# Mixture-of-experts layer of a decoder step: one-hot gather and scatter matmuls replaced by indirect DMA through DRAM, gate and up in steps of 512 columns

### What does this kernel compute?

```python
def moe_swiglu(h, router_w, w_gate, w_up, w_down):
    logits = (h @ router_w).astype(jnp.float32)
    top_val, top_idx = lax.top_k(logits, TOP_K)
    gates = jax.nn.softmax(top_val, axis=-1)
    combine = jnp.sum(jax.nn.one_hot(top_idx, N_EXPERTS, dtype=jnp.float32) * gates[..., None], axis=-2)
    y = jnp.zeros_like(h)
    for e in range(N_EXPERTS):
        y = y + combine[..., e:e + 1] * swiglu(h, w_gate[e], w_up[e], w_down[e])
    return y
```

### What was edited?

Rows travel through two DRAM buffers, `moe_rows_in` (XS, 13 x 128 rows of 1024) and `moe_rows_out` (YS, 12 x 128 rows).

- The router works on the raw residual: the gain is folded into the router's weights (`RW`), and the inverse norm, which doesn't alter which logits are largest, is applied per token when the rows are turned (`turn_rows`, `rows_hx`); the sum of squares is made by ScalarE while it reads the turned rows. The norm pass over `XT` and its matmuls with a mean matrix go.
- VectorE computes for each token and each of its two experts the row of the buffer (`DX`). GpSimd issues six indirect DMAs (two for each of three token tiles) that write the rows there. SyncE reads the 128 rows of an item with one plain DMA into `XG` (512 KB), TensorE turns them with 8 transposes (`turn_in`, in step 4 of the item before), ScalarE and VectorE split them (`copy_in`, `low_in`).
- `one_hot`, `gather`, `scatter` and the additions to `XT` in the loop go. An item's result goes to `moe_rows_out` with one plain DMA of 512 KB in the next item. After the last, GpSimd issues six indirect DMAs that fetch two rows for each token, and VectorE combines them with the gates and the turned residual into the output (`YO`).
- The buffers' 17 tiles that may be read unwritten are filled with zeros by SyncE's queue during the dense feed-forward stage, 512 KB each.
- Steps are 512 columns wide (FW): 7 steps, each with two gate pieces, two up pieces and two down pieces of 1 MB. A gate or up piece is 4 blocks of 128 rows by 512 columns in place of 8 by 256, so its rows in DRAM are 2 KB long and not 1 KB. Gate has bank 2, up bank 3, the transposes bank 6, without a second bank in turn. Down of step f - 1 follows up of step f.

The diff, cut:

```diff
+FW = 512
+MSTEPS = FE // FW
+MHID = 4 * MSTEPS
+MDN = 2 * MSTEPS
+MCH = MHID + MDN
...
+        XS = nc.dram_tensor("moe_rows_in", [TI_N * P, D], F32).ap()
+        YS = nc.dram_tensor("moe_rows_out", [MAXI * P, D], F32).ap()
+        FILLS = [(XS, i) for i in range(TI_N)] + [(YS, i) for i in range(E, MAXI)]
+        N_FILL = 16 * len(FILLS)
...
+            ORDER += [("gate", f, 0), ("gate", f, 1), ("up", f, 0), ("up", f, 1)]
+            ORDER += [("down", f - 1, 0), ("down", f - 1, 1)] if f >= 1 else []
+        ORDER += [("down", MSTEPS - 1, 0), ("down", MSTEPS - 1, 1)]
         PLACE = {key: c for c, key in enumerate(ORDER)}
+        X_FIRST = MRING + WRING - 1
+        X_NEXT = 24
+        Y_BACK = 12
...
+                if f == 3:
+                    sp.wait_ge(s_zt, 1)
+                if f >= 3:
+                    for rows, i in FILLS[3 * (f - 3):3 * (f - 2)]:
+                        sp.dma_start(rows[i * P:(i + 1) * P, :].rearrange("p (a n) -> p a n", n=512),
+                                     ZT[:, :].rearrange("p (o n) -> p o n", o=1).to_broadcast([P, 2, 512]))\
+                            .then_inc(s_yst, 16)
...
+            def rows_in(tile, after):
+
+                sp.wait_ge(*after)
+                sp.dma_start(XG[:, :], XS[tile * P:(tile + 1) * P, :] if isinstance(tile, int) else
+                             XS[bass.ds(tile * P, P), :]).then_inc(s_xl, 16)
+
+            def rows_out(tile, done):
+
+                sp.wait_ge(s_yee, tile * 2 + 4)
+                sp.dma_start(YS[bass.ds(tile * P, P), :], YE[:, :]).then_inc(done, 16)
...
+                    if isinstance(it, int) and c == X_FIRST:
+                        rows_in(0, (s_rows, 16 * 2 * NT))
+                    if not isinstance(it, int) and c == Y_BACK:
+                        rows_out(it - 1, s_yst)
+                    if c == X_NEXT:
+                        rows_in(it + 1, (s_xtp, it + 1))
...
+            pool.wait_ge(s_yst, N_FILL)
+            pool.wait_ge(s_dest, 1)
+            for t in range(NT):
+                pool.wait_ge(s_hx, 2 * (t + 1))
+                for c in range(2):
+                    pool.indirect_dma_start(XS, bass.IndirectOffsetOnAxis(ap=DX[0:TOK[t], c * NT + t:c * NT + t + 1],
+                                                                          axis=0),
+                                            HX[0:TOK[t], t, :], None).then_inc(s_rows, 16)
+            pool.wait_ge(s_ylast, 16)
+            for t in range(NT):
+                for c in range(2):
+                    pool.indirect_dma_start(GY[0:TOK[t], c, t, :], None, YS,
+                                            bass.IndirectOffsetOnAxis(ap=DX[0:TOK[t], c * NT + t:c * NT + t + 1],
+                                                                      axis=0)).then_inc(s_gy[t], 16)
...
+            def turn_rows(half):
+
+                for t in range(NT):
+                    for k in range(4):
+                        last = turn(PB[4 * (1 - half) + t][0:TOK[t], k * P:(k + 1) * P],
+                                    XT[:, 4 * half + k, t * P:t * P + TOK[t]], ident)
+                    last.then_inc(s_ht2, 1)
+
+            def router(half):
+
+                for k in range(4 * half, 4 * half + 4):
+                    last = mm(PB[7][0:E, 0:T], RW[:, k * E:(k + 1) * E], XT[:, k, :], start=(k == 0), stop=(k == DK - 1))
+                if half == 1:
+                    last.then_inc(s_lf, 1)
+
+            pe.wait_ge(s_xt, DK * 3 + 4)
+            turn_rows(0)
+            pe.wait_ge(s_zero, 4)
+            router(0)
+            pe.wait_ge(s_xt, DK * 4)
+            turn_rows(1)
+            router(1)
...
-            def gather(it, part):
-
-                if part == 0:
-                    pe.wait_ge(s_oh, it + 1)
-                for half in range(2):
-                    for k in range(4):
-                        at = (4 * half + k) * P
-                        for t in range(NT):
-                            last = mm(PB[2 * part + half][:, k * P:(k + 1) * P],
-                                      (HXH, HXL)[part][0:TOK[t], t, at:at + P],
-                                      OH[0:TOK[t], t, :], start=(t == 0), stop=(t == NT - 1))
-                    last.then_inc(s_ga, 1)
-
-            def scatter(it, ks):
-
-                pe.wait_ge(s_yee, it * 2 + 2)
-                pe.wait_ge(s_ot, it + 1)
-                pe.wait_ge(s_xe, it * 4 + 2)
-                for k in ks:
-                    if k >= 4:
-                        pe.wait_ge(s_add, it * DK + k - 3)
-                    mm(PB[SCATTER[k % 4]][:, 0:T], YE[:, k * P:(k + 1) * P], OT[:, :], start=True, stop=True)\
...
+            def turn_in(it):
+
+                pe.wait_ge(s_xl, it * 16 + 16)
+                for k in range(DK):
+                    last = turn(PB[k // 4][:, (k % 4) * P:(k % 4 + 1) * P], XG[:, k * P:(k + 1) * P], ident)
+                last.then_inc(s_xtp, 1)
...
+                    hidden("gate", f)
                     if f >= 1:
                         turn_hidden(f - 1)
-                    if f >= 2:
-                        project_down(f - 2)
-                gather(it + 1, 0)
-                turn_hidden(MSTEPS - 1)
-                gather(it + 1, 1)
-                project_down(MSTEPS - 2)
-                project_down(MSTEPS - 1)
-            scatter(n_items, range(DK))
-
-            pe.wait_ge(s_add, n_items * DK + DK)
+                    hidden("up", f)
+                    if f == 4:
+                        turn_in(it + 1)
+                    if f >= 1:
+                        project_down(f - 1, 0)
+                        if f == MSTEPS - 1:
+                            turn_hidden(f)
+                        project_down(f - 1, 1)
+                project_down(MSTEPS - 1, 0)
+                project_down(MSTEPS - 1, 1)
...
+                for c, (kind, f, half) in enumerate(ORDER):
+                    if c + WRING < MCH:
+                        high_moe(it, c + WRING)
+                    if kind == "gate" and half == 1:
+                        act.wait_ge(s_mm, it * MHID + 4 * f + 2)
+                        if f >= 2:
+                            act.wait_ge(s_ac, it * MSTEPS + f - 1)
+                        func(SI[:, f % 2, :], PB[2][:, :], ACT.Silu).then_inc(s_si, 1)
+                        if f >= 1:
+                            turned(f - 1)
+                    if (kind, f, half) == ("up", MSTEPS - 1, 1):
+                        act.wait_ge(s_mm, it * MHID + MHID)
+                        copy_in(it + 1)
+                    if (kind, f, half) == ("down", MSTEPS - 2, 0):
+                        turned(MSTEPS - 1)
...
+            def low_in(it):
+                for i in range(2):
+                    dve.wait_ge(s_xeh, it * 2 + i + 1)
+                    V.tensor_tensor(XEL[:, 4 * i:4 * i + 4, :], PB[i][:, :].rearrange("p (k n) -> p k n", n=P),
+                                    full(XEH[:, 4 * i:4 * i + 4, :]), ALU.subtract).then_inc(s_xel, 1)
...
+                def gated(f):
                     dve.wait_ge(s_si, it * MSTEPS + f + 1)
+                    dve.wait_ge(s_mm, it * MHID + 4 * f + 4)
                     if f >= 2:
                         dve.wait_ge(s_at, it * MSTEPS + f - 1)
-                    V.tensor_tensor(AC[:, f % 2, :], SI[:, f % 2, :], PB[2 + f % 2][:, IC:2 * IC], ALU.mult)\
-                        .then_inc(s_ac, 1)
-                    if f <= 1:
-                        for k in range(4 * f, 4 * f + 4):
-                            dve.wait_ge(s_sca, it * DK + k + 1)
-                            V.tensor_tensor(XT[:, k, :], XT[:, k, :], PB[SCATTER[k % 4]][:, 0:T], ALU.add)\
-                                .then_inc(s_add, 1)
-                    if f == 1:
-                        dve.wait_ge(s_oht, it + 1)
-                        V.tensor_copy(OT[:, :], PB[7][:, 0:T]).then_inc(s_ot, 1)
-                    if f == 6:
-                        one_hot(it + 1)
-                    if f >= 1:
+                    V.tensor_tensor(AC[:, f % 2, :], SI[:, f % 2, :], PB[3][:, :], ALU.mult).then_inc(s_ac, 1)
+
+                for c, (kind, f, half) in enumerate(ORDER):
+                    if (kind, f, half) == ("up", MSTEPS - 1, 1):
+                        gated(f)
+                    if c + WRING < MCH:
+                        low_moe(it, c + WRING)
+                    if kind == "up" and half == 1:
+                        if f < MSTEPS - 1:
+                            gated(f)
+                        else:
+                            low_in(it + 1)
+                    if kind == "gate" and half == 1 and f >= 1:
                         turned(f - 1)
-                    if f >= 2:
-                        n = min(PLACE[("down", f - 2)] + WRING, MCH - 1)
-                        for c in range(done, n + 1):
-                            low_moe(it, c)
-                        done = max(done, n + 1)
-                turned(MSTEPS - 1)
```

(8 more changed lines are left out.)

367 lines of the change are left out of this document (146 added, 221 removed).

### What did one profiled run look like?

One profiled execution on the slowest core, in us unless ns is written; L12 is line 12 of the kernel. 1 busy time (PEld: TensorE's weight loads), 2 busy tenths in 40 slices (PEclk: granted clock), 3 DMA queues, 4 the chain that ended last, 5 costly groups with the idle time before them and its releaser, 6 DMA issues.

```text
span 1988.3 us, 31639 instructions
## 1 busy us (share of the span) xinstructions
PE 1864.5 (94%) x12527; PEld 1720.8 (87%) x12527; DVE 1337.7 (67%) x1340; ACT 1080.2 (54%) x1049; POOL 57.6 (3%) x80
## 2 busy tenths in 40 slices
PE   5986999998998879799999999999999999999998
PEld 4964999998998779599899899899898898898997
DVE  3876255539642563589588598587686796895883
ACT  3425244433431562377567576576675675775773
POOL 2022000000010000000000000000000000000000
PEclk9987799999976989699899899899898998998998
DMA  7514255555563136199799799699699798997991
GB/s 237 174 49 145 64 185 177 179 181 188 186 220 117 54 107 211 64 330 357 245 337 359 235 338 366 212 353 361 220 358 312 255 355 282 308 353 267 316 364 42
DMA packets 342918, 470.29 MB, mean 237 GB/s; under 512 B 7881, under 2 KB 294729, under 8 KB 342520
## 3 DMA queue, kind: packets, MB, share of 16 engines
q1 hardware_dynamic: 334704, 438.84, 65.4%
q0 software_dynamic: 8080, 29.39, 4.5%
HBM read 456.53 MB, written 12.15 MB: 236 GB/s over the span
## 4 chain that ended last, share of the span: by engine, by line
PE 85%; DVE 9%; ACT 3%; issue 2%; DMA 1%; SPq 0%; ACTq 0%; DVEq 0%
PE bank L554 23%; PE bank L555 22%; PE bank L556 22%; PE bank L968 6%; PE bank L834 2%; DVE WL L1365 2%; PE bank L981 2%; PE bank L1010 1%; PE bank L772 1%; DVE even_CA L1424 1%; ACT WH L1067 1%; PE bank L669 1%; DVE RS L1439 1%; DMA R<-in_param 1%; DVE RS L1609 1%
## 5 line engine op out<-in xcount | busy, mean ns | idle before, releaser
L554 PE MATMUL bank<-WH,moe_XEH 128*128 128x256 f32 x1792 | 505.4, 282 | 14.2 <-issue 13.5
L1728 DVE TENSOR_TENSOR WL<-moe_MORE,WH 128x2048 fp32r<-128x2048 f32 x192 | 439.4, 2292 | 106.7 <-ACT WH L1281 102.4
L555 PE MATMUL bank<-WL,moe_XEH 128*128 128x256 f32 x1792 | 502.7, 281 | 0.0
L556 PE MATMUL bank<-WH,moe_XEL 128*128 128x256 f32 x1792 | 502.0, 280 | 0.0
L1281 ACT ACTIVATE WH<-moe_MORE 128x2048 fp32r<-128x2048 f32 x192 | 369.2, 1923 | 165.4 <-PE bank L556 165.2
L1728 DVE TENSOR_TENSOR WL<-ring,WH 128x2048 fp32r<-128x2048 f32 x144 | 330.0, 2292 | 119.9 <-ACT WH L1281 118.1
L554 PEld LDWEIGHTS bank<-WH,moe_XEH 128*128 128x128 f32 x1792 | 338.8, 189 | 19.8 <-issue 14.9
L555 PEld LDWEIGHTS bank<-WL,moe_XEH 128*128 128x128 f32 x1792 | 338.8, 189 | 4.7
L1281 ACT ACTIVATE WH<-ring 128x2048 fp32r<-128x2048 f32 x144 | 276.3, 1918 | 120.5 <-PE bank L556 120.5
L556 PEld LDWEIGHTS bank<-WH,moe_XEL 128*128 128x128 f32 x1792 | 338.9, 189 | 0.0
L554 PE MATMUL bank<-HH,WH 128*128 128x264 f32 x960 | 282.6, 294 | 19.3 <-DVE HL L1383 18.2
(11 more groups left out here) (317 smaller groups left out, 2241.1 us busy)
## 6 DMA issues: line engine op xcount, KB each, us to landing
moe_MORE<-in_moe_w_up SPq DMA_DIRECT2D x72, 1024.0 KB, 7.3
moe_MORE<-in_moe_w_gate SPq DMA_DIRECT2D x64, 1024.0 KB, 7.2
ring<-in_moe_w_down SPq DMA_DIRECT2D x56, 1024.0 KB, 7.1
moe_MORE<-in_moe_w_down SPq DMA_DIRECT2D x56, 1024.0 KB, 6.7
ring<-in_moe_w_gate SPq DMA_DIRECT2D x48, 1024.0 KB, 6.3
ring<-in_moe_w_up SPq DMA_DIRECT2D x40, 1024.0 KB, 7.1
ring<-in_w_in_odd SPq DMA_DIRECT2D x24, 1024.0 KB, 5.2
ring<-in_ffn_w_gate SPq DMA_DIRECT2D x11, 1024.0 KB, 5.3
```

The source lines that it names most:

```text
L554: mm(out, lh, rh, start=start, stop=False)
L555: mm(out, lh, rl, start=False, stop=False)
L556: return mm(out, ll, rh, start=False, stop=stop)
L1728: V.tensor_tensor(WL[:, q % WRING, :], chunk(q), full(WH[:, q % WRING, :]), ALU.subtract)\
```

### How fast was the old version?

| | |
|---|---|
| median of 3 runs | 1990.79 us (1987.89 to 1991.41) |
| profiled execution, span from first to last instruction | 1988.3 us |
| TensorE busy | 1864.5 us (94%) |
| VectorE busy | 1337.7 us (67%) |
| ScalarE busy | 1080.2 us (54%) |
| bytes moved, mean rate | 470.29 MB, 237 GB/s |
| expert loop, first to last matmul | 834.4 to 1976.0 us |

### What was predicted before the run?

TensorE was taken to bound the kernel: 824.8 us to the loop start, eight bodies of 123.7, 3 for slow first products and 22 after make a 1839.4 span; with 2.5 to the median, 1842 us, range 1812 to 1890.

### What happened to the run time?

New time over old: 0.9366, so faster.

| | before | after |
|---|---|---|
| median of the runs | 1990.22 us (4 runs, 1987.89 to 1991.41) | 1862.95 us (4 runs, 1858.9 to 1866.45) |
| profiled execution, its span | 1988.3 us | 1858.9 us, 1857.2 us |
| mean granted clock | 0.925 | 0.942 |

The ratio is 0.9366, 95% interval 0.935 to 0.9383. The forecast was 1842 us with a range of 1812 to 1890: the sign, the size and the range held, the time lies 21 us above the forecast. In the profile the span of 1857.2 is 17.8 us over the predicted 1839.4, and the rest is the offset between one execution and the median.

The account below looks back on a forecast made before the run.

Parts of the forecast that it names:

- The wait for ATL: At the seam between experts, TensorE waits 2.5 us in each body for the low part of the last hidden values.
- The start of the loop: Ahead of the expert loop: router, scatters, read back, turn and split end at 824.8 us, against 834.4 before.
- The tail: After the loop: result copy and store, six gathers, landing, last combinations and output take 22 us, against 12.3 before.
- I take the clock to stay at 1.00 through the new body.: In each body: no low clock once the gather goes, so 2.4 us of slow down products go too.
- a rival with waits in every step: TensorE waits in each of seven steps and the clock falls; half the products slow gives 2243 us; chance 0.02.
- The pace 0.228: In each body: a 512-column matmul takes 0.228 us from start to start, so 504 take 114.9 us.
- Gate and up at 512 columns: 1.8 us less.: In each body: 336 gate and up matmuls of 512 columns take 76.6 us on TensorE, for 78.4 before.
- The issue gap of 1.3 us at the branch: In each body: TensorE's gap after the loop branch stays, counted at 1.3 us.
- DMA as the bound: Rival: longer rows move no faster than 348 GB/s, a body takes 129.6 us, 1889 in all; chance 0.15.
- The wait hidden: Rival: engines reach the seam's late operations sooner, saving 8 x 2.5 us, 1822 in all; chance 0.11.
- Dear indirect transfers: Rival before and after the loop: twelve indirect DMAs cost 3.7 us each, 1868 in all; chance 0.06.
- Zeros in the buffers: In the dense stage: 8.9 MB of fills cost nothing, or 26 us if all were uncovered.

Follow-up runs that it names:

- the reordered seam: The changed kernel with the values for the last down product made ahead of the next rows' copies and a weight piece on ScalarE and VectorE: 1829.3 us.
- the dummies: The changed kernel with ten extra 512-column matmuls into an unused bank, ahead of TensorE's wait for the last low hidden values in each body: 1849.8 us.
- five dummies: The changed kernel with five extra 512-column matmuls ahead of that wait in each body, leaving TensorE idle for 1.2 us: 1846.9 us.

### Why was the prediction right, and what was off in it?

**Its core held.** Gather and scatter went, with their low clock, and eight bodies of 143 us became eight of 126. The wait for ATL is 2.42 us (2.5), in every body and for the values the prediction named. The count of VectorE's and ScalarE's operations at the seam gave the wait to a tenth of a microsecond, and the reordered seam, in which it is gone, confirms it.

**The start of the loop came out by luck in part:** 825.2 us, forecast 824.8. TensorE's last product ahead of the stage was done 3.4 us earlier than in the profile before (786.4 for 789.8), as executions differ, and the logits came another 1.3 us sooner. Against that the six scatters took 10.1 us and not 9, the last landed 4.4 us after them and not 3.5, the rows were read back in 5.9 and not 3.7 behind three weight pieces, and turn and split took 4.4 for 3.9. The tail took 22.4 us (22), with the errors named below under the indirect transfers.

**The 17.8 us are in the bodies: 126.1 for 123.7,** eight times 2.4 less the 1.5 us of the body without a fall of the clock. Two terms were too low, a third was wrong within the second, and others gave some back.
- *"I take the clock to stay at 1.00 through the new body."* This step failed. The prediction had priced the wait by its length alone. The clock falls behind it, and the dummies put this at 1.6 us a body. The prediction feared a falling clock only as a rival with waits in every step; one wait in a body is enough.
- *The pace 0.228.* It was read over eleven steps just behind two transposes. The step ahead of those eleven took 0.31 us, and all twelve took 2.83 us, 0.236 each. Long stretches have 0.2333, twice the 0.1167 of 256 columns. Over 504 products that is 2.7 us. The row for 256 columns was in the prediction and its double would have been the check.
- *"Gate and up at 512 columns: 1.8 us less."* The pace gives nothing, by the same misreading; the run with 256-column gates shows it. Nor does it give the 0.9 us a body that the Trainium skill (TensorE: Matmul & The Clock Gate, section Back-to-back issue gap) would have: its 109 and 216 ns stand against 117 and 233 here. But "nearly worthless on TensorE" is wrong all the same, for a reason that the prediction did not look at, the length of the program (below).
- *The issue gap of 1.3 us at the branch* is gone: no wait stands there but one of 0.2 us for WL. It was the fetch of the body's program, 1.2 to 2.6 us in seven bodies of the kernel before. The transposes took 3.3 us, not 4.0.

Together 2.7 (pace) + 1.6 (clock) - 1.1 (branch) - 0.7 (transposes) - 0.1 (wait) = 2.4 us a body, which is what was measured.

**What the wider steps did.** The prediction gave the longer rows no gain, since the transfers were hidden in its body of 123.7, and the runs show none by themselves. Its price per row was right: queued gate pieces moved at 387 to 388 GB/s in three windows from 768 to 780 us, the number that it had worked out for 2 KB rows. With its own prices for the old rows, 3.01 and 2.55 us a piece, the new body would have needed 122.5 us of transfers; at a flat 348 GB/s it would have been 129.6. The bodies with 1 KB rows and the old seam took 129.4 on average, but that is no confirmation of the flat rate: the reordered seam brought them to 126.2, and no piece was late in either. The gain lay elsewhere. Taking gate and up in 256 columns again gave back 21 of the 127 us between before and after (some 23 by the ratios, and 29 at the reordered seam), and the traces put this down to the program that no longer fits, its holes at the branch and the low clock behind them. The other 102 to 106 us are gather and scatter, indirect transfers and router together. These were not taken apart by a run.

**The rivals.** *DMA as the bound* gave 1889, and by the Trainium skill's limit of 358 GB/s (DMA: Bandwidth & Descriptors, section Bandwidth) 1860, three microseconds from what was measured. That is chance: the same bytes ran in 1829 us once the seam was reordered, at 371 GB/s, and more bytes at 383. The trace does not agree with a limit of 358 for this kernel's rows; the kernel with 1 KB rows moved 358, but did not wait for transfers. *The wait hidden* gave 1822 with the clock free, and the reordered seam has 1829. *Dear indirect transfers*: one of 128 rows holds GpSimd for 0.95 to 1.05 us and a gap of 0.30 follows, 1.3 in all, where 1.5 was taken. In the tail two terms erred against each other: the combinations are twelve of 0.75 us, 9 us and not 2, but they begin 6.6 us after the first gather (1839.33 to 1845.97), beside the later ones, where 12 us had been counted for six gathers and a landing.

**Zeros in the buffers** cost nothing that shows: the last product ahead of the expert stage, long behind the fills, is done at 786.4 us here and at 789.8 before, and executions of one kernel differ there by about as much. They were not tried alone.

### What carries over to other kernels?

Price a stall of the matrix engine by its length and by the products behind it that run at the low clock; then try first to move the late operation ahead of those that are not yet needed, which here was worth 34 us and cost nothing.

Fewer, wider instructions can pay though the pace per column is the same. In a loop written out over hundreds of matmuls, look at the engine's branch and at the instruction queue: if packets come in every pass, the program is being fetched again, and a shorter body can end that. It was worth 21 to 29 us here.

When a run that alters two things comes out at the number of a theory, look for the wait that the theory names. The run with 1 KB rows had the time of a transfer limit, and not one late transfer. And take a pace from a long stretch, away from a restart, and check it against the double of the half-sized one.

### What did the runs show of the hardware?

- **The clock and a short idle time.** Behind 2.4 us of idle time at the seam TensorE as a rule ran one to two microseconds at full pace, then six to eight products at 0.43 us, then at 0.23 again; twice in the changed kernel the slow ones came at once, and 2 of 24 such holes had none behind them. Behind 1.2 us of idle time there was no fall in eight of eight (five dummies).
- **The program of a loop.** With 540 or 708 matmuls in a body TensorE's branch took 0.2 us and the instruction queue was still after the first body. With 876 and about 930 it took 3.3 to 6.7 us and 58 to 59 packets of 16 KB came between 960 and 1800 us. Where between 708 and 876 the change lies was not tried.
- **DMA share.** 1.00 to 1.01 went with 371 GB/s, and 1.02 with 381 to 383 when there was more to move. With 1 KB rows the share was 1.05 at 358, and pieces still landed 4.2 us or more ahead of use. The share does not tell where the limit is; adding bytes, and the time from landing to use, do.
- **Indirect transfers.** A gather or a scatter of 128 rows of 4 KB takes GpSimd 1.3 us with its gap. The last two scatters, of eight rows each, held it for 2.70 and 1.88 us (with the first rows loaded earlier too); the last two gathers, of as many rows, for 0.88 and 0.86. Why is open.
